# Modulation products spread over three attentions, constants behind w_in, and the feed-forward half's first operand made at the start of the last attention

## What was changed

Of the modulation products, piece 2 stays in attention 0 (second quarter), pieces 3 and 4 and half of 5 are made in attention 1, and the last half in attention 2. Pieces 4 and 5 are loaded in halves of 512 columns, into the last quarter of V and kT; the rows of 3, 4 and 5 are written out in one piece. `w_o` is loaded ahead of piece 3, no longer behind piece 5. The constants of the gating, of lambda and of the sub-layer norm are loaded behind the first part of `w_in`, the cosines and sines behind the first x; VectorE prepares them ahead of the u projection (`params`), where it did so at the head of its program, and x of block 1 is asked for behind the last part of `w_in`. `h2` and `h2T` of the first feed-forward block are made right before and at the start of the last attention, into two buffers in turn.

```diff
-MOD_LATE = (2, 3, 4, 5)
+ROWS = (MOD_EARLY, (2,), (3, 4, 5))
...
@@ -207,24 +214,31 @@
         if nx:
             out += [(("hT", gb + 1, 0), 0.0), (("hT", gb + 1, 1), 0.0), (("h", gb + 1, 2), 0.0), (("h", gb + 1, 3), 0.0),
                     (("hT", gb + 1, 2), 0.0), (("hT", gb + 1, 3), 0.0)]
+        else:
+            out += [(("h2T", 0, 0), 0.0), (("h2T", 0, 1), 0.0), (("h2", 0, 2), 0.0), (("h2", 0, 3), 0.0),
+                    (("h2T", 0, 2), 0.0), (("h2T", 0, 3), 0.0)]
         for tt in range(4):
             if gb > 0:
                 out += [(("wo", gb - 1, tt, h, p), 0.87) for h in range(2) for p in range(2)]
             out += [(("sv", gb, tt), 0.45)]
-            if gb == 0:
-                if tt > 0:
-                    out += [(("row", MOD_LATE[tt - 1]), 0.2)]
-                if tt == 1:
-                    out += [(("bc", "G", 2, 0), 0.0)]
-                out += [(("mod", MOD_LATE[tt], 0), 1.6), (("mod", MOD_LATE[tt], 1), 1.6)]
-            if gb == LAST:
-                out += [(("h2", 0, tt), 0.0), (("h2T", 0, tt), 0.0)]
+            if (gb, tt) == (0, 1):
+                out += [(("mod", 2, 0), 0.9), (("mod", 2, 1), 0.9)]
+            if (gb, tt) == (0, 3):
+                out += [(("row", 1), 0.2), (("bc", "G", 2, 0), 0.0)]
             if gb > 0:
                 out += [(("lnA", gb - 1, tt), 0.0)]
             if nx:
                 out += [(("q", gb + 1, tt, p), 0.87) for p in range(2)]
             if gb > 0:
                 out += [(("lnG", gb - 1, tt), 0.0)]
+            if (gb, tt) == (1, 0):
+                out += [(("mod", 3, 0), 0.9), (("mod", 3, 1), 0.9)]
+            elif gb == 1:
+                out += [(("mod", 3 + (tt + 1) // 2, (tt + 1) % 2), 0.9)]
+            elif (gb, tt) == (2, 0):
+                out += [(("mod", 5, 1), 0.9)]
+            elif (gb, tt) == (2, 1):
+                out += [(("row", 2), 0.2)]
             if kv:
                 out += [(("k", gb + 1, tt, p), 0.87) for p in range(2)]
             if gb > 0:
@@ -235,8 +249,6 @@
                 out += [(("qkT", gb + 1, tt - 1, w), 0.0) for w in range(2 if kv else 1)]
         if nx:
             out += [(("qkT", gb + 1, 3, w), 0.0) for w in range(2 if kv else 1)]
-        if gb == 0:
-            out += [(("row", MOD_LATE[3]), 0.2)]
         return out
...
         if gb + 1 < NGB:
             out += [("h", gb + 1, 0), ("h", gb + 1, 1)]
+        else:
+            out += [("h2", 0, 0), ("h2", 0, 1)]
...
-    plan += [("row", gi) for gi in MOD_EARLY]
+    plan += [("row", 0)]
...
         def mod(gi, half):
-            g = ("mod", gi)
...
+            g = ("mod", gi, half)
+            bank = bank_for(g)
+            if gi == MOD_EARLY[0] and half == 0:
+                pe.wait_ge(sem("cact"), at("cact"))
+                pe.wait_ge(sem("const"), at("const"))
+            if gi in MOD_EARLY and half == 0:
+                pe.wait_ge(sem("adaearly%d" % gi), 16)
+            elif gi >= 4 or (gi not in MOD_EARLY and half == 0):
+                for part in range(2):
+                    pe.wait_ge(sem("ada%d" % part), at("ada%d" % part, (gi, half)))
+            for c in range(4):
                 for kc in range(8):
...
         def mod(gi, half):
-            if gi in MOD_EARLY or half == 0:
+            if gi in MOD_EARLY or (gi < 4 and half == 0):
                 return
-            n = MOD_LATE.index(gi)
-            pool.wait_ge(sem("mod_mm"), at("mod_mm", gi))
-            if n < 3:
-                load_ada(MOD_LATE[n + 1])
-            else:
-                up(pool.memset(V[:, 8:16, :, 128:130], 1.0), "vone", 1)
-            if n == 2:
+            pool.wait_ge(sem("mod_mm"), at("mod_mm", (gi, half)))
+            if gi == 2:
                 for kc in range(8):
                     up(pool.dma_start(out=w_o[:, kc, :], in_=wo_d[kc * 128:(kc + 1) * 128, :]), "wo%d" % kc, None, 16)
+                load_ada(3)
+            elif (gi, half) == (3, 1):
+                up(pool.memset(V[:, 8:12, :, 128:130], 1.0), "vone", 1)
+                load_ada_half(4, 0)
+            elif (gi, half) == (5, 1):
+                up(pool.memset(V[:, 12:16, :, 128:130], 1.0), "vone", 2)
+            else:
+                load_ada_half(gi + half, 1 - half)
...
-            if (blk, tt) != (0, 0):
-                pblk, ptt = (blk, tt - 1) if tt else (blk - 1, 3)
-                pool.wait_ge(sem("h2T%d" % ptt), at("h2T%d" % ptt, pblk))
+            if blk == 0:
+                name, ptt, pblk = ("h2T", tt - 2, 0) if tt >= 2 else ("hT", tt + 2, LAST)
             else:
-                pool.wait_ge(sem("hT2"), at("hT2", LAST))
-            modulated(xt2[tt % 2], hb0, "h2mod", (blk, tt))
+                name, ptt, pblk = ("h2T", tt - 1, blk) if tt else ("h2T", 3, blk - 1)
+            pool.wait_ge(sem("%s%d" % (name, ptt)), at("%s%d" % (name, ptt), pblk))
+            if (blk, tt) == (1, 0):
+                pool.wait_ge(sem("h2T2"), at("h2T2", 0))
+            modulated(xt2[tt % 2], hb1 if blk == 0 and tt % 2 else hb0, "h2mod", (blk, tt))
...
+        for tt in (1, 3):
+            pool.wait_ge(sem("h2T%d" % tt), at("h2T%d" % tt, 0))
         for k in range(NB, NCH):
             load_d(k)
...
         up(sp.dma_start(out=tri_f[:], in_=tri_d[:, :]), "tri", None, 16)
-        for dst, src in ((cos_t[:], cos_d[:, :]), (sin_t[:], sin_d[:, :]), (adabT[:], adabT_d[:, :]),
-                         (sglg[:], sglg_d[0:1, :].partition_broadcast(128)), (sglb[:], sglb_d[0:1, :].partition_broadcast(128))):
-            up(sp.dma_start(out=dst, in_=src), "param", None, 16)
-        sp.wait_ge(sem("sgzero"), at("sgzero"))
-        up(sp.dma_start(out=sgub[0:3, :], in_=sgb_d[0:1, :].partition_broadcast(3)), "param", None, 16)
-        up(sp.dma_start(out=WTf, in_=sgwT_d.rearrange("g s t -> s g t")), "param", None, 16)
-        up(sp.dma_start(out=lam4, in_=lam_d[0:1, :].partition_broadcast(128)), "param", None, 16)
-        up(sp.dma_start(out=gsrow[:], in_=subg_d[0:1, :].partition_broadcast(128)), "param", "gs", 16)
+        up(sp.dma_start(out=adabT[:], in_=adabT_d[:, :]), "adabT", None, 16)
+
+        def params():
+            sp.wait_ge(sem("win0"), 16)
+            up(sp.dma_start(out=sglg[:], in_=sglg_d[0:1, :].partition_broadcast(128)), "param", None, 16)
+            up(sp.dma_start(out=sglb[:], in_=sglb_d[0:1, :].partition_broadcast(128)), "param", None, 16)
+            sp.wait_ge(sem("sgzero"), at("sgzero"))
+            up(sp.dma_start(out=sgub[0:3, :], in_=sgb_d[0:1, :].partition_broadcast(3)), "param", None, 16)
+            up(sp.dma_start(out=WTf, in_=sgwT_d.rearrange("g s t -> s g t")), "param", None, 16)
+            up(sp.dma_start(out=lam4, in_=lam_d[0:1, :].partition_broadcast(128)), "param", None, 16)
+            up(sp.dma_start(out=gsrow[:], in_=subg_d[0:1, :].partition_broadcast(128)), "param", "gs", 16)
...
         for tt in range(4):
             load_a1(0, tt)
+        up(sp.dma_start(out=cos_t[:], in_=cos_d[:, :]), "rot", None, 16)
+        up(sp.dma_start(out=sin_t[:], in_=sin_d[:, :]), "rot", None, 16)
+
         def late_params():
             up(sp.dma_start(out=ln1g[:], in_=ln1g_d[0:1, :].partition_broadcast(128)), "ln1p", None, 16)
             up(sp.dma_start(out=ln1b[:], in_=ln1b_d[0:1, :].partition_broadcast(128)), "ln1p", None, 16)
...
                 bc(*args)
+                if args == ("T", 3, 0):
+                    load_t(0, 0)
+                    load_t(0, 1)
...
             elif kind == "hT":
                 hT_t(*args)
-                if it[1] == 1:
-                    load_a1(2, it[2])
-                else:
+                if it[1] > 1:
                     load_a4(it[1] - 2, it[2])
+                elif it[2] == 3:
+                    late_params()
...
@@ -1399,19 +1438,19 @@
             elif kind == "score" and it[1:] == (LAST, 0, 0):
                 for tt in range(4):
                     load_a4(LAST - 1, tt)
-                load_t(0, 0)
-                load_t(0, 1)
             elif kind == "lnB":
                 stored(*args)
-            elif it == ("v", 0, 0, 0):
+            elif it == ("q", 0, 0, 0):
+                params()
+                sp.wait_ge(sem("win2"), 16)
                 for tt in range(4):
                     load_a1(1, tt)
-            elif it == ("u", 0, 0, 0):
-                late_params()
             elif kind == "u" and it[2:] == (0, 0) and 0 <= it[1] - 2 < NGB - 3:
                 load_a1(it[1] + 1, 3)
             elif kind == "qkT":
                 qkT(*args)
+                if it[1] == 1 and it[3] == 1:
+                    load_a1(2, it[2])
```

More of the change, by code:

```diff
@@ L184, in build, with stage_of, row_of @@
     esB.close()
-    def stage_of(gi, kc):
+    def stage_of(gi, half, kc):
         if gi in early_stage:
-            return early_stage[gi][:, kc, :]
-        return late_stage[kc // 4][:, kc % 4, :]
+            return early_stage[gi][:, kc, half * 512:(half + 1) * 512]
+        if gi < 4:
```

(58 more changed lines are left out.)

69 lines of the change are left out of this document (48 added, 21 removed).

## What the kernel has to compute

```python
def reference(x, c, ada_w, ada_b, w_in, ..., w_o, ..., w_gate, w_up, w_down, ln2_g, ln2_b):
    c_act = jax.nn.silu(c)
    mod = c_act @ ada_w[l] + ada_b[l]             # [16,1024] @ [1024, 6*1024]
    shift1, scale1, gate1, shift2, scale2, gate2 = jnp.split(mod, 6, axis=-1)
    h = x * (1.0 + scale1) + shift1               # x: [16, 2048, 1024]
    proj = h @ w_in[l]                            # 2560 columns: q, k, v, and u, v of the gating
    attn_out = _diff_attention(q, k, v, lam, ...)  # 4 heads, two softmaxes each, causal, v of 128
    sgu_out = _spatial_gating(gelu(proj[..., 1536:]), ...)
    mix = concat([attn_out, sgu_out]) @ w_o[l]
    x = _layernorm(ALPHA * x + gate1 * mix, ln1_g[l], ln1_b[l])
    h2 = x * (1.0 + scale2) + shift2
    ffn = (silu(h2 @ w_gate[l]) * (h2 @ w_up[l])) @ w_down[l]     # 2816 wide
    x = _layernorm(ALPHA * x + gate2 * ffn, ln2_g[l], ln2_b[l])
    return x
```

## The kernel as it stood

| | us |
|---|---|
| timed runs, median (lowest to highest) | 1865.78 (1864.33 to 1868.05) |
| the profiled execution's own time | 1869.35 |
| its span on the slowest core, core 7 | 1867.9 |
| spans of the eight cores | 1844.7 to 1867.9 |
| TensorE matmul busy | 1643.1 (88%) |
| VectorE busy | 971.7 (52%) |
| ScalarE busy | 535.8 (29%) |
| GpSimd busy | 484.2 (26%) |

### Profiler output for the unedited kernel

The page is one execution under the profiler, slowest core; times in us unless marked ns, Lnnn a source line. Parts: engine busy times, 40 slices in busy tenths (PEclk is TensorE's granted clock), DMA queues, the critical chain, the costliest instruction groups (busy, mean ns, idle before and its releaser), DMA issues.

```text
span 1867.9 us, 26901 instructions; the slowest of 8 cores (1844.7 to 1867.9 us)
## 1 busy us (share of the span) xinstructions
PE 1643.1 (88%) x9702; PEld 782.8 (42%) x9702; DVE 971.7 (52%) x1619; ACT 535.8 (29%) x789; POOL 484.2 (26%) x309
## 2 busy tenths in 40 slices
PE   0755799998988798977598999999999999999998
PEld 0423344444433344444243444444444444444443
DVE  1142587766768787755462715327263362723516
ACT  0322355667533456666111010110101101011110
POOL 1052234233141515152322313113141130412201
PEclk9976899999989899999799999999999999999999
DMA  9969544344234343295889402214032140311201
GB/s 165 187 124 148 92 109 107 90 106 102 72 91 101 104 113 99 51 198 84 107 171 190 137 5 85 73 26 138 18 90 80 34 124 1 102 56 46 91 1 68
DMA packets 180821, 176.75 MB, mean 95 GB/s; under 512 B 116851, under 2 KB 141779, under 8 KB 180694
## 3 DMA queue, kind: packets, MB, share of 16 engines
q1 hardware_dynamic: 144246, 137.81, 27.9%
q0 software_dynamic: 36448, 37.23, 14.3%
HBM read 151.36 MB, written 33.60 MB: 99 GB/s over the span
## 4 chain that ended last, share of the span: by engine, by line
PE 63%; DMA 10%; DVE 8%; issue 8%; POOL 6%; ACT 2%; SPq 2%; another core or an unknown queue 0%; DVEq 0%; POOLq 0%; ACTq 0%
PE pair L626 14%; PE pair L631 14%; PE bank L645 10%; PE bank L577 5%; PE pair L483 5%; PE pair L555 3%; DMA kT<-ada_w 3%; PE bank L483 2%; PE bank L527 2%; POOL hb L1140 2%; DMA xbuf<-x 2%; PE pair L527 2%; DMA h2T<-hb 2%; ACT P L760 1%; DMA xt<-y 1%
## 5 line engine op out<-in xcount | busy, mean ns | idle before, releaser
L626 PE MATMUL pair<-h2T,wg_sb 128*128 128x512 bf16 x1408 | 334.3, 380 | 21.1 <-DMA h2T<-hb 21.1
L1050 DVE TENSOR_TENSOR gT<-pair,sg 128x512 bf16<-128x512 f32 x176 | 121.5, 691 | 439.5 <-PE pair L631 439.5
L760 ACT ACTIVATE P<-pair 128x1024 bf16<-128x1024 f32 (+1 forms) x320 | 281.0, 900 | 230.7 <-PE pair L560 125.2
L799 ACT ACTIVATE sg<-pair 128x512 f32<-128x512 f32 x176 | 105.1, 597 | 815.6 <-PE pair L626 815.6
L631 PE MATMUL pair<-h2T,wu_sb 128*128 128x512 bf16 x1408 | 333.7, 380 | 0.0
L645 PE MATMUL bank<-wd_sb,gT 128*128 128x512 bf16 x1408 | 308.6, 381 | 8.1 <-DMA wd_sb<-w_down 5.5
L626 PEld LDWEIGHTS pair<-h2T,wg_sb 128*128 128x128 bf16 x1408 | 138.0, 98 | 188.1 <-issue 22.9
L645 PEld LDWEIGHTS bank<-wd_sb,gT 128*128 128x128 bf16 x1408 | 137.7, 98 | 177.7 <-issue 14.4
L631 PEld LDWEIGHTS pair<-h2T,wu_sb 128*128 128x128 bf16 x1408 | 138.1, 98 | 167.2 <-issue 2.0
L1137 POOL TENSOR_TENSOR xt<-xt,srow 128x1024 f32<-128x1024 f32 x32 | 76.3, 2384 | 457.3 <-DMA h2T<-hb 360.0
L483 PE MATMUL pair<-w_in_sb,hT 128*128 128x512 bf16 x664 | 172.9, 402 | 24.6 <-DVE rtmp L925 7.6
(11 more groups left out here) (143 smaller groups left out, 1672.3 us busy)
## 6 DMA issues: line engine op xcount, KB each, us to landing
xbuf<-x SPq DMA_DIRECT2D x64, 512.0 KB, 4.6
y<-xbuf SPq DMA_DIRECT2D x32, 512.0 KB, 3.1
xt<-y SPq DMA_DIRECT2D x32, 512.0 KB, 5.2
xr<-y SPq DMA_DIRECT2D x32, 512.0 KB, 3.7
y<-xr SPq DMA_DIRECT2D x32, 512.0 KB, 2.7
wg_sb<-w_gate POOLq DMA_DIRECT2D x11, 512.0 KB, 17.1
wu_sb<-w_up POOLq DMA_DIRECT2D x11, 512.0 KB, 21.2
wd_sb<-w_down POOLq DMA_DIRECT2D x11, 512.0 KB, 32.4
```

The costliest lines, as they stand in the source:

```text
L626: mm = pe.matmul(banks[bg][:, :], wg[f // 2][:, kc, (f % 2) * 128:(f % 2 + 1) * 128], h2T[:, kc, :], start=(kc == 0), stop=(kc == 7))
L760: a = act.activation(out=Pt[n % 3][:, :, q0:512], in_=pairs[pair_of(gb, kt)][:, :, q0:512], func=AF.Exp, scale=0.125)
L799: a = act.activation(out=sg[f % 2][:], in_=banks[2 * (f % 2)][:, :], func=AF.Silu)
L1050: i = v.tensor_tensor(out=gT[:, f, :], in0=banks[2 * (f % 2) + 1][:, :], in1=sg[f % 2][:], op=ALU.mult)
```

## Measured

The kernel now needs 1.0% less time.

The changed kernel takes 1847.59 us (median) against 1866.91 us before, a ratio of 0.9896 (95% interval 0.9876 to 0.9915). It is faster by about 1.0%, or 19 us, where 56 us were forecast.

A forecast was written before the change was run, and what follows sets the result against it. TensorE was taken to set the time, with the change acting where it idles for transfers. Attention 0, start and end: 36 + 4 + 16 = 56 us, so 1866 - 56 = 1810 us, range 1796 to 1830.

The forecast's parts named there:

- Attention 0: 36 us forecast: In attention 0, removing TensorE's three weight waits (34.1 us) and some 6 us of lower clock, less 4 us, gains about 36 us.
- The three waits for pieces of ada_w: In attention 0, products of pieces 3, 4 and 5 each wait for weights: 18.98 + 6.86 + 8.22 = 34.1 us.
- the 4 us set for what would stay exposed: Set against attention 0's gain: 4 us for the first transpose of h and VectorE's moved constants in the shorter stage.
- the spread products would be covered: In attentions 1 and 2, products a quarter attention apart, all but piece 3 loading half as much at a time, were expected covered.
- The rival named in the prediction: Attention 1: late staged pieces and w_o, five waits of 7 to 10 us; w_down returns end gain; about 1872 us; slower 0.03.
- Start: 4 us forecast: At the start, about 1.2 MB of constants leave the path ahead of x: 4 to 7 us, some returning; gain about 4 us.
- Last attention and feed-forward: 16 us forecast: Between last attention and feed-forward, TensorE's h2T wait, about 23 us with the clock restart, goes; less 7 us, gain about 16 us.
- The wait for the first feed-forward operand: After the last attention TensorE waits 21.09 us for h2T, which would be ready long before; about 23 us with the clock restart.
- the 7 us taken back for everything else: At the end, 7 us deducted for VectorE's late end of the last head and less time for w_down loads.

## Looking back

### Why the prediction was wrong

The forecast was 56 us and the kernel got 19 us faster. The main cause: the prediction counted the waits that the change takes away as idle time of TensorE alone, and set little or nothing for what would meet TensorE in their place. In attention 0 the change put 8 MB of reads (w_o and piece 3 of ada_w) right ahead of the small transposes of q and k, and TensorE stood 14.85 + 3.80 us for work that hung on these. With w_o issued a part at a time and piece 3 after the attention, the same bytes in another order, attention 0 took 81.4 us and not 90.4. By the stages, about 15 us of the forecast are missing in attention 0, 12 in attentions 1 and 2 and 14 at the end, less some small gains elsewhere.

**Attention 0: 36 us forecast, 21.1 measured.** The three waits for pieces of ada_w did go. They were 34.1 us on the slowest core, from which the prediction took them, and 32.0 us at the median of the eight; the whole stage was 116.5 us there and 111.5 at the median. The step that failed was the 4 us set for what would stay exposed. On core 6 that came to 21.5 us: 14.85 + 3.80 us of waits for exponentials, which the kernel before did not have, and 2.8 us more for the first transposed h (8.25 us, where it was 5.44). The prediction had named the second of these and not the first. Before the change TensorE's wait for piece 3 had kept the two kinds of transfers apart: the transposes were issued at 152.54 and 153.92 us, as that piece landed, and the next piece only at 155.80. After it, the reads of w_o and piece 3 are issued 6 to 11 us ahead of the transposes. The first of these took 17 us, and ScalarE, whose next instruction was the copy that needed it, waited 17.70 us. That the reads delay it is shown by the run with them spread (9 us less in attention 0, transposes of 6 to 7 us at the median); that run still had waits of 7.36 and 4.67 us for exponentials (core 1), which were not followed up. The Trainium skill, "DMA: Bandwidth & Descriptors", section "Queues, rings and completion order", says that each DMA engine takes turns between the queues that have work for it; by that rule a transpose on another queue is not spared the burst, and the trace agrees (issued at 139.20 us, it kept ScalarE until 156.41). Part of the 21.1 us is also no saving: six half products, about 0.87 us each, left this stage for the next ones.

**Attentions 1 and 2: nothing forecast, 12.4 us lost.** The prediction held that the spread products would be covered. The moved products themselves, for which it set nothing, are 4.3 us of attention 1's 11.6. Most of the rest is a chain of two stops. A half product holds a PSUM bank until VectorE empties it, behind a 3.43 us operation of the layer norm; TensorE stood 1.6 to 3.2 us on every core, and from 10 to 20 us behind piece 3 the cores were granted 0.63 to 1.00 of the clock, with a median of 0.79. When VectorE emptied the bank first, the clock there was 1.00 on all eight, but the low clock came ten microseconds later (median 0.83, where it had been 1.00), with a wait of up to 3.86 us for the next half piece on four cores, and the stage went from 99.4 to 98.7 us only. Cutting the loads of pieces 3, 4 and 5 to a quarter alone gave 98.4, both together 93.9, with the full clock in both places. (The smaller loads also free the DMA engines, so what the second stop costs by itself is not shown.) Issuing an eighth of piece 3's matmuls gained nothing, with the clock still at a median of 0.77: the low clock goes with the stops and not with the narrow matmuls, though not every stop of this size draws it. The rival named in the prediction, pieces that come late in attention 1, was thus real, but hid behind the release, and its waits were at most 3.86 us and not 7 to 10.

Over attentions 0 and 1 together the change keeps 9.5 us (111.5 + 87.8 us before, 90.4 + 99.4 after). With the loads cut to a quarter and the banks of piece 3 emptied first, the two took 82.0 + 93.9 us, and a core's span fell from 1841.2 to 1824.8 us: about 14 us of the missing gain hang on those transfers and on the one release.

**Start: 4 us forecast, 4.9 measured** (88.6 to 83.7 us up to the first u projection; 85.5 us when run again, 82.4 to 86.4 us in the experiments). The direction and size held.

**Last attention and feed-forward: 16 us forecast, 2.2 measured against the kernel before, 7.6 against the changed kernel with this part put back.** The wait for the first feed-forward operand did go, to 0.21 us. It was 21.09 us on the slowest core and 18.4 at the median. The step that failed was the 7 us taken back for everything else; some 16 us came back, in three places. First, GpSimd: the early operand's work and eight weight loads stand ahead of a 0.63 us power of the layer norm, which came 12 us late, and one of TensorE's waits at the output projections rose from 7.51 to 15.33 us. Over the whole last attention these waits rose from 18.4 to 21.5 us at the median, about 3 us for which the forecast had no term. With part of that work moved behind the power they were 18.1 us again, and the last attention 3.9 us shorter. Second, the first gate and up phase grew from 92.0 to 101.0 us. The forecast had this place right and its size too small: TensorE waits 4.67 us for the last head's transpose and 3.37 us for VectorE, which closes that head between two gate products, where it had waited 0.57. Third, the time from the first down product to the end is 3.7 us longer; the wait for w_down is only 1.5 us of it (5.5 before, 7.0 after), and the rest was not followed up. 18.4 less 3, 9.0 and 3.7 us is 2.7, near the 2.2 measured.

**The range.** Each term was set by the one wait that the rows showed, with a small sum for all else. The terms that failed all failed in this one direction, so the time, 1847.59 us, lay 18 us above the upper bound of 1830.

### What to carry to other kernels

An idle stretch of the busiest engine is shared: ask of every wait that a change removes what the other engines and the DMA queues did in it, and where that work will be met next. Read the wait on all cores, as the slowest one overstates it. A large burst of loads should not be issued just ahead of small transfers that an engine with other work queued behind needs soon. And a small result that holds a PSUM bank, or a short operation that others wait for, belongs ahead of long work in its engine's order; where one such wait is removed alone and nothing is gained, look for the second in the same chain before the theory is dropped.

### What the runs showed of the hardware

- A transpose of 128 tokens of q took 17 us from issue when 8 MB of reads had been issued on another queue 6 to 11 us earlier. The median of it and the next was 10.6 us, and 7.0 us with those reads spread.
- The layer norm's 128x1024 subtract and multiply on VectorE (L872) took 3.43 us when it began together with GpSimd's addition of two 128x1024 tensors, and 1.28 us where GpSimd had no such work. The Trainium skill, "GPSIMD Engine Reference", section "1. Specifications", says that GpSimd's way to SBUF is shared with VectorE, with contention where a VectorE instruction has two SBUF inputs; the trace agrees (3.43 against 1.28 us). It added 2.15 us to the time for which that operation kept the bank from being emptied.
- Stops of 1.6 to 3.2 us in otherwise thin work went with a low clock behind them, which costs more than the stop. From 10 to 20 us behind the product that leads to the stop, eight cores were granted 0.63 to 1.00 (median 0.79); with VectorE's order changed and the stop gone, all eight had 1.00. Two cores of the eight had the stop and kept 1.00.
